# Weight transfers of 1 MB into pairs of ring slots, in a hybrid retention, state-space and SwiGLU block

### Which function is being tuned?

```python
h = rmsnorm(x, norm_mix_g)
proj = h @ w_in                                  # 2048 x 5120: q, k, v, g, u
y_ret = retention_group(rope(q), rope(k), v, g, ret_gn_g)   # 8 heads of 128
y1 = gelu(s5_scan(u) + d_skip * u)               # 64 groups of 16 channels
y_ssm = rmsnorm(y1 * sigmoid(y1 @ w_glu + b_glu), ssm_out_g)
x = x + concat(y_ret, y_ssm) @ w_out             # 2048 x 2048
h = rmsnorm(x, norm_ffn_g)
x = x + (silu(h @ w_gate) * (h @ w_up)) @ w_down # 2048 x 5632, 5632 x 2048
out = rmsnorm(x, norm_final_g)
```

### What does the change do?

One transfer now brings two chunks of a weight (four blocks of 128 rows) into two neighbouring slots, and signals the semaphore of the even slot; ScalarE waits on that one for both chunks. A pair is issued once both of its slots are free. The eight chunks of the GLU weights keep transfers of their own, with a semaphore for each slot. The ring, the splits and the matmuls stay.

```diff
-            return w[k * P:(k + 2) * P, c * NCOL:(c + 1) * NCOL].rearrange("(b p) n -> p b n", p=P)
+            return w[k * P:(k + 4) * P, c * NCOL:(c + 1) * NCOL].rearrange("(b p) n -> p b n", p=P)
 ...
             def load(n, src, turn=None):
                 slot = n % RAW
                 if turn is not None:
-                    sp.wait_ge(S["low_done"], turn * TURN + (n - RAW + 1))
+                    sp.wait_ge(S["low_done"], turn * TURN + (n - RAW + 2))
                 elif n >= RAW:
-                    sp.wait_ge(S["low_done"], n - RAW + 1)
-                glu = turn is None and GLU0 <= n < RET0
-                sp.dma_start((raw4 if glu else raw2)[:, slot], src).then_inc(d_raw[slot], 16)
+                    sp.wait_ge(S["low_done"], n - RAW + 2)
+                to = raw[:, slot:slot + 2].rearrange("p s (b n) -> p (s b) n", b=2)
+                sp.dma_start(to, src).then_inc(d_raw[slot], 16)
+
+            def load_glu(n, src):
+                sp.wait_ge(S["low_done"], n - RAW + 1)
+                sp.dma_start(raw4[:, n % RAW], src).then_inc(d_raw[n % RAW], 16)
 ...
             for n in range(LOOP0):
                 before(n)
-                load(n, chunk_source(n))
+                if GLU0 <= n < RET0:
+                    load_glu(n, chunk_source(n))
+                elif n % 2 == 0:
+                    load(n, chunk_source(n))
 ...
-                for c in range(TURN):
+                for c in range(0, TURN, 2):
 ...
-                        src = w[k * P:(k + 2) * P, bass.ds((j + 1) * NCOL, NCOL)]
+                        src = w[k * P:(k + 4) * P, bass.ds((j + 1) * NCOL, NCOL)]
 ...
-                        col, k = divmod(c - 2 * GRP, 2)
-                        src = A["w_down"][bass.ds(j * (4 * P) + 2 * k * P, 2 * P), col * NCOL:(col + 1) * NCOL]
+                        col = (c - 2 * GRP) // 2
+                        src = A["w_down"][bass.ds(j * (4 * P), 4 * P), col * NCOL:(col + 1) * NCOL]
 ...
             def high(n, turn=None, at=None):
                 if turn is None:
-                    act.wait_ge(d_raw[n % RAW], 16 * (n // RAW + 1))
+                    if n % 2 and GLU0 <= n < RET0:
+                        act.wait_ge(d_raw[n % RAW], 16 * ((n - GLU0) // RAW + 1))
+                    else:
+                        act.wait_ge(d_raw[n % RAW // 2 * 2], 16 * (n // RAW + 1))
```

More of the change, by code:

```diff
@@ L314, in s5_group @@
             return slice(BG * b, BG * (b + 1))
-        raw2 = raw[:].rearrange("p s (b n) -> p s b n", b=2)
         raw4 = raw[:].rearrange("p s (b n) -> p s b n", b=4)
@@ L390, in _ @@
                         k = 2 * (c % GRP)
-                        src = w[k * P:(k + 2) * P, bass.ds((j + 1) * NCOL, NCOL)]
+                        src = w[k * P:(k + 4) * P, bass.ds((j + 1) * NCOL, NCOL)]
                     else:
-                        col, k = divmod(c - 2 * GRP, 2)
-                        src = A["w_down"][bass.ds(j * (4 * P) + 2 * k * P, 2 * P), col * NCOL:(col + 1) * NCOL]
+                        col = (c - 2 * GRP) // 2
+                        src = A["w_down"][bass.ds(j * (4 * P), 4 * P), col * NCOL:(col + 1) * NCOL]
                     load(LOOP0 + c, src.rearrange("(b p) n -> p b n", p=P), turn=j)
[L396 to L399, removed]
+            for c in range(0, GRP, 2):
+                col = c // 2
+                row = (FG - 1) * 4 * P
+                load(TAIL0 + c, A["w_down"][row:row + 4 * P, col * NCOL:(col + 1) * NCOL]
                      .rearrange("(b p) n -> p b n", p=P))
@@ L417, in high @@
                     s = at
-                    act.wait_ge(d_raw[s % RAW], turn * (16 * TURN // RAW) + 16 * (s // RAW + 1))
+                    act.wait_ge(d_raw[s % RAW // 2 * 2], turn * (16 * TURN // RAW) + 16 * (s // RAW + 1))
                     act.wait_ge(S["pe_done"], turn * TURN + (s - SPL + 1))
```

### Where does the old version spend its time?

One profiled execution on the slowest core, in us unless ns is written; L12 is line 12 of the kernel. 1 busy time (PEld: TensorE's weight loads), 2 busy tenths in 40 slices (PEclk: granted clock), 3 DMA queues, 4 the chain that ended last, 5 costly groups with the idle time before them and its releaser, 6 DMA issues.

```text
span 1139.4 us, 15164 instructions
## 1 busy us (share of the span) xinstructions
PE 1123.2 (99%) x5624; PEld 928.3 (81%) x5624; DVE 715.5 (63%) x781; ACT 531.8 (47%) x633; POOL 88.9 (8%) x130
## 2 busy tenths in 40 slices
PE   9999999999999999999999999999999999999996
PEld 6788778888988888888888888888888888888885
DVE  7999997655865655465555546555564645556466
ACT  6759544344743653434334343443434343343443
POOL 8130243320100000000000000000000000000000
PEclk9999999999999999999999999999999999999998
DMA  9784687954666667666665666666566666666652
GB/s 353 266 237 131 200 231 238 260 167 148 218 209 198 178 181 236 185 188 191 193 191 188 193 186 195 188 188 200 184 189 189 193 184 193 194 185 197 187 187 93
DMA packets 115384, 225.32 MB, mean 198 GB/s; under 512 B 8593, under 2 KB 13073, under 8 KB 114705
## 3 DMA queue, kind: packets, MB, share of 16 engines
q1 hardware_dynamic: 111104, 215.07, 61.2%
q0 software_dynamic: 3808, 9.31, 3.2%
q10 hardware_dynamic: 432, 0.41, 0.1%
HBM read 218.59 MB, written 5.11 MB: 196 GB/s over the span
## 4 chain that ended last, share of the span: by engine, by line
PE 88%; DVE 7%; DMA 2%; issue 1%; ACT 1%; POOL 0%; POOLq 0%; DVEq 0%; SPq 0%
PE ps L1363 27%; PE ps L1365 27%; PE ps L1364 27%; DVE w_lo L755 2%; DMA raw<-in_w_in 2%; PE ps L1583 1%; PE ps L1656 1%; PE ps L1657 1%; PE ps L1655 1%; PE ps L1501 1%; PE ps L1484 1%; DVE cl_t L955 0%; DMA swapped<-state 0%; PE ps L1519 0%; PE ps L1415 0%
## 5 line engine op out<-in xcount | busy, mean ns | idle before, releaser
L755 DVE TENSOR_TENSOR w_lo<-raw,w_hi 128x1024 fp32r<-128x1024 f32 x384 | 468.2, 1224 | 390.5 <-ACT w_hi L420 390.2
L420 ACT ACTIVATE w_hi<-raw 128x1024 fp32r<-128x1024 f32 x384 | 407.2, 1061 | 571.0 <-PE ps L1365 515.8
L1363 PE MATMUL ps<-w_hi,actA_hi 128*128 128x512 f32 x576 | 227.4, 395 | 3.0 <-DVE w_lo L755 3.0
L1365 PE MATMUL ps<-w_hi,actA_lo 128*128 128x512 f32 x576 | 224.4, 390 | 0.0
L1364 PE MATMUL ps<-w_lo,actA_hi 128*128 128x512 f32 x576 | 224.3, 389 | 0.0
L1365 PE MATMUL ps<-w_hi,h2B_lo 128*128 128x512 f32 x352 | 137.0, 389 | 0.0
L1363 PE MATMUL ps<-w_hi,h2B_hi 128*128 128x512 f32 x352 | 136.9, 389 | 0.0
L1364 PE MATMUL ps<-w_lo,h2B_hi 128*128 128x512 f32 x352 | 136.9, 389 | 0.0
L1363 PEld LDWEIGHTS ps<-w_hi,actA_hi 128*128 128x128 f32 x576 | 108.2, 188 | 27.4 <-DVE w_lo L755 3.0
L1365 PEld LDWEIGHTS ps<-w_hi,actA_lo 128*128 128x128 f32 x576 | 108.1, 188 | 22.9
L1364 PEld LDWEIGHTS ps<-w_lo,actA_hi 128*128 128x128 f32 x576 | 108.3, 188 | 21.5
(11 more groups left out here) (250 smaller groups left out, 984.1 us busy)
## 6 DMA issues: line engine op xcount, KB each, us to landing
raw<-in_w_gate SPq DMA_DIRECT2D x88, 512.0 KB, 3.7
raw<-in_w_up SPq DMA_DIRECT2D x88, 512.0 KB, 3.7
raw<-in_w_down SPq DMA_DIRECT2D x88, 512.0 KB, 3.8
raw<-in_w_in SPq DMA_DIRECT2D x80, 512.0 KB, 5.1
raw<-in_w_out SPq DMA_DIRECT2D x32, 512.0 KB, 4.4
k_tab<-k_scratch POOLq DMA_DIRECT2D x64, 64.0 KB, 3.9
raw<-in_ssm_w_glu SPq DMA_DIRECT2D x8, 512.0 KB, 3.5
xT<-in_xT SPq DMA_DIRECT2D x8, 256.0 KB, 6.5
```

The costliest lines, as they stand in the source:

```text
L420: nc.scalar.activation(w_hi[:, s % SPL], raw[:, s % RAW], ACT.Copy).then_inc(S["high_done"], 1)
L755: tt(w_lo[:, s % SPL], raw[:, s % RAW], w_hi[:, s % SPL].bitcast(F32), ALU.subtract).then_inc(S["low_done"], 1)
L1363: mm(o, x_hi, h, start=first, stop=False)
L1365: return mm(o, x_lo, h, start=False, stop=last)
```

### How fast was the old version?

| what | before |
|---|---|
| time, median of 3 | 1141.75 us |
| profiled execution, its own time | 1141.24 us |
| its span | 1139.4 us |
| TensorE busy | 1123.2 us (99%) |
| VectorE busy | 715.5 us (63%) |
| ScalarE busy | 531.8 us (47%) |
| DMA mean over the span | 198 GB/s |
| `w_in` chunk, issue to landing, median | 5.1 us |
| `w_gate` chunk, issue to landing, median | 3.7 us |

### What did the forecast say?

The prediction took TensorE to set the time from about 50 us on, with early delays reaching it. It summed 1141.75 + 2.5 + 0.5 to about 1144.7 us, range 1141.5 to 1149 us.

### Faster or slower?

Slower: a run takes 0.68% more time than it did.

| what | before | after |
|---|---|---|
| time, median | 1141.74 us (4 runs) | 1149.15 us (4 runs) |
| ratio, 95% interval | | 1.0068 [1.0055, 1.008] |
| span of the profiled execution | 1139.4 us | 1147.4 us |
| TensorE busy, 5624 matmuls in both | 1123.2 us | 1126.3 us |
| VectorE busy | 715.5 us | 715.6 us |

The kernel is slower by 7.4 us. The first view is busy time by stretch, of the kernel after; its columns are those of the earlier trace rows.

The account below looks back on a forecast made before the run.

Parts of the forecast that it names:

- the FFN: Steady stretch from 400 to 700 us, TensorE busy throughout: a larger transfer can hide there, so no effect either way.
- the start: Before TensorE takes over at 49.88 us: delays of the first chunks reach TensorE, about 2.5 us.
- 1.35 us for the first chunk: First matmul: chunk 0 is released only when its whole pair has landed, +1.35 us.
- 1.35 us for chunk 8: Early ring: chunk 8 waits for the bytes of chunk 9, again 1.35 us.
- up to 1.2 us for the later issue: Early queue: each pair is issued only when both slots are free, one split later, up to another 1.2 us in gaps.
- a late VectorE gives little back: From 120 to 160 us VectorE is busy 39.73 of 40 us, so little of a delay is recovered; TensorE idles 2.1 us.
- the change acts on the end only through the beginning: Chain of waits: transfers, ScalarE and VectorE hold it until TensorE takes over at 49.88 us, so only early delays count.
- later pairs: Pairs after the early chunks may cost VectorE another 0.5 us.
- the sign of this: VectorE busy 39.73 of 40 us from 120 to 160 us, read as little time being given back there.
- The two sides of a pair: Early chunks: waiting for the partner's bytes, 1.35 us, and issue only once both slots are free, up to 1.2 us.
- The other side: VectorE catches up before 120 us, TensorE's 2.1 us idle shrinks, odd chunks arrive earlier: 1141.3 us; over 0.2% faster 0.07.

### Why was the prediction wrong?

**The main cause.** With pairs of chunks (512 KB of a weight each) a ring of four slots refills in two steps instead of four. A pair of `w_in` leaves only when VectorE has finished with both old chunks, and the even chunk is split only when the odd one has landed too. Up to 165 us VectorE is nearly full (150.82 of 165 us in the kernel before), so the pairs that come late enough to stop it cost time, and TensorE is then short of split chunks. VectorE had done 7.0 us less work at 165 us (143.80 us against 150.82 us), and the kernel was 7.4 us slower, 1149.15 us against 1141.74 us. With single chunks in `w_in` and pairs everywhere else it took 1142.37 us.

**What held.** The forecast was slower, at 1144.7 us. It gave the FFN no part in that, rightly: TensorE was busy for all 300 us of the stretch from 400 to 700 us in both kernels. It priced the start at 2.5 us. With pairs for chunks 0 to 9 of `w_in` and from the output projection on, the kernel took 1144.91 us, 2.5 us more than with single chunks in all of `w_in`, and VectorE reached chunk 8 at 30.41 us instead of 28.04 us. That the size fits so well is in part luck. The terms named for it, 1.35 us for the first chunk, 1.35 us for chunk 8 and up to 1.2 us for the later issue, come to 3.9 us, and the forecast did not say which of them overlap. With the change VectorE began chunk 0 1.3 us late (8.30 against 7.03 us), was 0.8 us behind at chunk 5 (19.63 against 18.87 us), and lost the rest mainly at chunk 6 (24.25 against 22.12 us), not at chunk 8. It also said that a late VectorE gives little back, and its lag was 5.4 us at chunk 23 and still 5.0 us at chunk 37.

**The step that failed.** The prediction said that the change acts on the end only through the beginning, as TensorE takes over the chain of waits (the work that ended last, followed back step by step) at 49.88 us, and gave "later pairs" 0.5 us. The pairs of chunks 10 to 79 cost 4.2 us on top of the start (1149.15 - 1144.91), and 6.3 us where the chunks of the start were left single (1148.64 - 1142.37). That was an error of reading as well as of size. TensorE takes the chain at 49.88 us, but not for good. From 83.86 us until 155 us the chain of the kernel before runs almost wholly through VectorE (start us, us, what):

```profile
83.86 1.09 DVE wb L880
...
101.03 1.23 DVE w_lo L755
102.25 1.27 DVE cl L954
...
128.09 1.22 DVE w_lo L755
...
142.51 2.33 DVE w_lo L755 x2
...
153.73 1.23 DVE w_lo L755
```

The prediction used the sign of this, VectorE busy for 39.73 of the 40 us from 120 to 160 us, only to say that nothing would be given back. The same number says that what stops VectorE there goes into the time. In the kernel before, ScalarE began the split of chunk 40 at 130.46 us, after a wait for TensorE and not for the bytes:

```profile
130.46 1.06 ACT L420 ACTIVATE w_hi<-raw 128x1024 fp32r<-128x1024 f32 x1 [1.93 <-PE ps L1365]
```

With pairs the transfer of that chunk was issued at 134.32 us, when VectorE had finished chunk 37 (start 133.08 us, 1.23 us). It landed 6.96 us later, and VectorE stood still for 1.80 us.

**The two sides of a pair.** The forecast counted both, but only for the start. With each chunk in a transfer of 512 KB, both issued once both slots were free but each split at its own landing, the kernel was 4.0 us slower than before (1145.44 us). With each issued when its own slot was free but the even chunk split only when both had landed, it was 5.5 us slower (1147.02 us). Both waits together, still in transfers of 512 KB, cost 10.3 us (1151.84 us). So the change's 7.4 us is about their sum less what one transfer of 1 MB seems to save against two of 512 KB under the same waits, 2.7 us. The intervals of those last two kernels just overlap, so that saving is likely, not certain. All three runs, like the change itself, also issue the loads that stood between two chunks behind the second one, and no run shows what that costs by itself.

**The transfers themselves.** From 400 to 700 us the DMA engines' busy share fell from 0.64 to 0.59 for the same 193 GB/s. That does not come from the size alone. In the run with two transfers of 512 KB for each pair, issued together and each split at its own landing, the share was 0.57:

```profile
400.00:700.00 300.00, 300.00 (x1345) 248.78 (x1344) 162.37 (x145) 129.83 (x136) 1.27 (x4) 1.00 0.57 193
```

The Trainium skill, "DMA: Bandwidth & Descriptors", section "Rules for kernel authors", advises 1 MiB or more per DMA for bandwidth. No such gain over 512 KB shows here: from 15 to 30 us, where the DMA share is 1.04 in both kernels, they moved 401 GB/s before and 403 GB/s after. The same section of the Trainium skill advises to issue a DMA early and wait on its semaphore late. In this ring a pair is issued later, and its even chunk waits longer, and the measured total is a loss.

**The other side.** The forecast's case for a faster kernel was that VectorE would catch up before 120 us and TensorE's idle time from 120 to 160 us would shrink. VectorE was still 5.0 us behind at chunk 37, and that idle time grew from 2.1 us to 3.75 us (40 - 36.25):

```profile
120.00:160.00 40.00, 36.25 (x222) 28.30 (x222) 35.95 (x36) 18.78 (x34) 9.24 (x18) 0.96 0.65 199
```

TensorE's waits for a split in the whole kernel, before and after (us in total, times, longest):

```profile
PE ps L1363 <- DVE w_lo L755: 4.8, 6, 1.0
```

```profile
PE ps L1373 <- DVE w_lo L765: 9.3, 9, 3.0
```

### What carries over to other kernels?

When two loads of a ring are joined, both the release of the slots and the landing become joint, so the ring loses depth even if its bytes stay the same; ask which engine frees the slots and whether that engine has time to spare. Read this by stretch: 296 chunks of this kernel could come in pairs with no measurable loss (1142.37 us against 1141.48 us) where TensorE was the limit, and the 80 chunks of `w_in` lost about 7 us where VectorE was nearly full. And follow the chain of waits past the point where the bottleneck engine first takes it over: a stretch in which a second engine is full is a place where every stop of that engine counts.

### What did the runs show of the hardware?

TensorE's clock fell after its longest wait in the kernel after. Busy time by stretch, the clock behind the last bracket:

```profile
148.00:150.00 2.00, 0.00 (x0) 0.00 (x0) 2.00 (x2) 1.11 (x2) 0.00 (x0) 1.00 0.06 10
150.00:152.00 2.00, 1.00 (x2) 0.84 (x3) 2.00 (x3) 0.00 (x0) 1.05 (x2) 0.68 0.43 94
152.00:154.00 2.00, 2.00 (x6) 1.61 (x5) 2.00 (x4) 0.00 (x0) 0.75 (x1) 0.50 0.95 243
154.00:156.00 2.00, 2.00 (x9) 1.57 (x9) 1.97 (x2) 0.00 (x0) 0.00 (x0) 0.97 1.03 359
```

TensorE had idled 3.04 us up to 151.00 us; from 152 to 154 us the granted clock is 0.50, the lower of its two levels (1.2 of 2.4 GHz), and it is back at 0.97 in the next stretch. At the lower level matmuls followed each other every 0.43 us, against 0.23 us before the wait. With both chunks of a pair issued together but each split at its own landing, the same wait is 2.41 us long and ends at 146.84 us, and the clock falls too:

```profile
148.00:150.00 2.00, 2.00 (x7) 1.57 (x6) 2.00 (x3) 0.00 (x0) 0.75 (x1) 0.54 0.96 258
```

The waits of the kernel before from 120 to 160 us, 0.9 us at most, show no such dip (1.00 in that stretch). With each chunk issued when its slot was free and the even one split at the joint landing, TensorE waited 2.93 us up to 9.71 us for the first split chunk, and the clock was 1.00 from 10 to 12 us. In the kernel after, the dip does not show in VectorE's pace: its lag behind the kernel before is 7.2 us at chunk 41 (149.75 us) and still 7.2 us at chunk 49 (174.31 us). What the dip costs in the total was not measured.
